# Router on un-normalised rows with stationary weights, and a mixture-of-experts loop that finishes one expert before the next

## The diff under test

Router: the raw halves of a row tile are transposed as soon as they are added, with no wait for the norm. The gain is multiplied into the router weights, the logits are made transposed, with the weights as the stationary operand (two accumulations of contraction chunks in the two halves of the output partitions), copied out, and folded and turned back by one more product with two stacked identities; the inverse root is applied to the logits. Rows for `h_dram` are gained on VectorE and scaled on ScalarE, which also issues their store. Tile 3's transposed rows get a home of their own, so `hT` is free once three tiles have their logits.

Loads: of the third expert's first three loads, gate now goes out ahead of the last two ring slots' waits, and down behind the logits of three tiles, ahead of up.

Experts: up to expert 4 the old order holds; from expert 5 on TensorE does gate and up, the next rows' transposition, hidden transposition and down of the same expert. The load of down e+3 stands behind gate and up e+3. GpSimd stores an output before it fetches the next rows. The wait for the down product of expert 29 ahead of the read-back is gone.

```diff
+        def pe_half(pe, l, t, h):
+            pe.wait_ge(o_ev.s, half_added(l, t, h))
...
+            for c in range(4):
+                i = nc.tensor.transpose(half_bank(l, t, h)[:, c * P:(c + 1) * P],
+                                        xv[:, t, HALF * h + c:HALF * (h + 1):4], ident)
+            i.then_inc(n_hp.s, 1)
...
+        def act_rows(act, A_, l, t):
+            act.wait_ge(q_ri.s, NT * l + t + 1)
+            act.wait_ge(q_g.s, 2 * NT * l + half_order(l, t, 1))
+            A_(nc.scalar.activation(hN[:, t, :], hN[:, t, :], ACT.Copy, scale=QRI[:, t:t + 1]), q_h)
+            act.wait_ge(q_h.s, NT * l + t + 1)
+            act.dma_start(h_dram[t * P:(t + 1) * P, :], hN[:, t, :]).then_inc(h_st, 16)
...
+        def dve_logits(dve, V, l, t):
+            dve.wait_ge(g_lgC.s, 4 * l + (2 if t == NT - 1 else 1))
+            V(nc.vector.scalar_tensor_tensor(rt("lg")[:, 36 * t:36 * t + 36], logits_home(t), QRI[:, t:t + 1],
+                                             rt("bias"), ALU.mult, ALU.add))
...
-        def pe_logits(pe, l, t):
...
-            for c in range(KC):
-                i = nc.tensor.matmul(bank[7][:, 36 * t:36 * t + 36], hT[:, c, t * P:(t + 1) * P], wr[:, c, :],
-                                     start=c == 0, stop=c == KC - 1)
+        def pe_logits(pe, l, t, h):
...
+            for j in range(2):
+                for part in range(2):
+                    c = 4 * h + 2 * part + j
+                    w = rt("wr_runs")[:, 36 * c:36 * c + 64]
+                    i = nc.tensor.matmul(lt_home(t)[64 * part:64 * part + 64, :], w, half_home(t, h)[:, 2 * part + j, :],
+                                         start=h + j == 0, stop=h + j == 2)
+        def pe_fold(pe, l, last):
+            pe.wait_ge(g_wle.s, 3 * l + 2 + last)
+            for t in (range(NT - 1, NT) if last else range(NT - 1)):
+                i = nc.tensor.matmul(logits_home(t), LTS[:, P * t:P * (t + 1)], rt("fold"), start=True, stop=True)
+            i.then_inc(g_lgC.s, 1)
...
+            def whole(e, par, c, turn=0, last=False):
+                gate_up(e, par, c, turn)
                 if not last:
-                    pe.wait_ge(xg_ld[o], x_count(e, par))
-                    pe.sem_inc(passed, 1)
-                    pe_x(o, e_xt)
...
-                if not first:
-                    down(e, par, c - 1, turn)
+                    next_rows(e, par)
+                hidden(e, par)
+                down(e, par, c, turn)
...
             for e in range(1, 5):
-                step(e, e % 2, e)
+                ahead(e)
+            hidden(4, 0)
...
+            down(4, 0, 4)
+            whole(5, 1, 5)
+            whole(6, 0, 6)
             with pe.Fori(0, (NE - 8) // 6) as i:
                 for c in range(7, 13):
-                    step(i * 6 + c, c % 2, c, i * 2)
+                    whole(i * 6 + c, c % 2, c, i * 2)
             n = overflow_count(pe, l)
-            step(NE - 1, 1, NE - 1, last=True)
-            pe.wait_ge(e_h, b0 + NE)
-            pe_ht(1, e_ht)
-            down(NE, 0, NE - 1)
+            whole(NE - 1, 1, NE - 1, last=True)
...
         def sp_moe(sp, l, frees, next_loads):
-            for free, slots in frees:
+            b2 = NE * l + 2
+            for n, (free, slots) in enumerate(frees):
+                if n == 2:
+                    if l == 0:
+                        sp.wait_ge(yr_tr.s, 4)
+                    sp.dma_start(W2[0], wg_v[b2]).then_inc(w2_in[0], 16)
                 free(sp)
...
-            sp.dma_start(W2[0], wg_v[b2]).then_inc(w2_in[0], 16)
+            sp.wait_ge(g_lt.s, NT * l + NT - 1)
+            sp.dma_start(W2[2], wd_v[b2]).then_inc(w2_in[2], 16)
             sp.wait_ge(h_st, 16 * NT * (l + 1) + 16)
-            sp.wait_ge(n_hp.s, 16 * (l + 1))
             sp.dma_start(W2[1], wu_v[b2]).then_inc(w2_in[1], 16)
-            sp.wait_ge(g_lg.s, l + 1)
-            sp.wait_ge(xg_ld[0], 16 * (NE // 2) * l + 16)
-            sp.dma_start(W2[2], wd_v[b2]).then_inc(w2_in[2], 16)
...
+            rows(4, 1)
             with sp.Fori(0, (NE - 8) // 6) as i:
                 for c in range(5, 11):
                     gate_up(i * 6 + c, c % 3)
-                    rows(i * 6 + (c - 1), (c - 1) % 3)
-            rows(NE - 4, (NE - 4) % 3)
-            sp.wait_ge(e_dn, b0 + NE - 2)
+                    rows(i * 6 + c, c % 3)
```

More of the change, by code:

```diff
@@ L197, in encoder @@
         passed = sem("wait_passed")
-        x_in = [sem(f"x_tile{t}_loaded") for t in range(NT)]
+        x_in = [sem(f"x_or_y_rows_of_tile{t}_loaded") for t in range(NT)]
         class Count:
@@ L309, in dve_norm_rows @@
                 dve.wait_ge(gn_in if n else id_in, 16 * n if n else 32)
[L310 to L318, removed]
+            V(nc.vector.scalar_tensor_tensor(hN[:, t, :], xv[:, t, :], ss[3], GN[:, :], ALU.mult, ALU.mult), n_h)
         def dve_norm_evacs(dve, V, n):
@@ L364, in hT_ready, with half_bank, half_home, half_order @@
             eng.wait_ge(n_ed.s, copied_dve(n, NT - 1))
+        DUMP = [cut(WK, 9216 + HALF * b, HALF) for b in range(2)]
+        HT3 = cut(WK, 10240, KC * P).rearrange("p (c n) -> p c n", c=KC)
+        def half_bank(l, t, h):
+            return bank[(2 * t + h) % 4 if l else t]
+        def half_home(t, h):
+            return (HT3 if t == NT - 1 else hT[:, :, t * P:(t + 1) * P])[:, 4 * h:4 * h + 4, :]
+        def half_order(l, t, h):
+            return 2 * t + h + 1 if l else NT * h + t + 1
@@ new lines, in half_added @@
+        def half_added(l, t, h):
+            if l == 0:
+                return NT * h + t + 1
+            return 2 * NT + (4 * t + 2 * (h + 1) if t < NT - 1 else 4 * (NT - 1) + h + 1)
+        def pe_half(pe, l, t, h):
+            pe.wait_ge(o_ev.s, half_added(l, t, h))
+            if l == 0 and h:
+                pe.wait_ge(n_ea.s, NT + t + 1)
+            if l and t >= 2:
+                pe.wait_ge(n_ed.s if h else n_ea.s, copied_dve(3, t - 2) if h else NT * 3 + t - 1)
+            for c in range(4):
+                i = nc.tensor.transpose(half_bank(l, t, h)[:, c * P:(c + 1) * P],
+                                        xv[:, t, HALF * h + c:HALF * (h + 1):4], ident)
+            i.then_inc(n_hp.s, 1)
@@ new lines, in act_half_square, with act_root @@
+        def act_half_square(act, A_, l, t, h):
+            act.wait_ge(o_ev.s, half_added(l, t, h))
+            n, i = 2 * l + 1, half_order(l, t, h)
+            if i > 2:
+                act.wait_ge(n_sq.s, NT * (n + n // 2) + i - 2)
+            A_(nc.scalar.activation(DUMP[i % 2], xv[:, t, HALF * h:HALF * (h + 1)], ACT.Square,
+                                    accum_out=QS[:, 2 * t + h:2 * t + h + 1]), n_sq)
+        def act_root(act, A_, l, t):
+            n = 2 * l + 1
+            act.wait_ge(n_ms.s, NT * n + t + 1)
+            act.wait_ge(n_sq.s, NT * (n + n // 2) + half_order(l, t, 1))
+            A_(nc.scalar.activation(QRT[:, t:t + 1], QS[:, 2 * t + 1:2 * t + 2], ACT.Sqrt, bias=QB[:, t:t + 1],
+                                    scale=1.0 / D), n_rt)
@@ new lines, in act_half_out @@
+        def act_half_out(act, A_, l, t):
+            act.wait_ge(n_hp.s, 8 * (2 * l + 1) + half_order(l, t, 0))
+            A_(nc.scalar.copy(half_home(t, 0), half_bank(l, t, 0)[:, :].rearrange("p (c n) -> p c n", c=4)), n_ea)
+        def act_rows(act, A_, l, t):
[4 more added lines that the diff above has]
+            act.dma_start(h_dram[t * P:(t + 1) * P, :], hN[:, t, :]).then_inc(h_st, 16)
@@ new lines, in dve_half_gain, with dve_half_mean @@
+        def dve_half_gain(dve, V, l, t, h):
+            x4, g4 = (a[:, HALF * h:HALF * (h + 1)].rearrange("p (q g c) -> p g q c", g=2, c=4) for a in (xv[:, t, :], GN[:, :]))
+            o = hN[:, t, :].rearrange("p (g q c) -> p g q c", g=2, c=4)[:, :, 64 * h:64 * h + 64, :]
+            if t + h == 0:
+                dve.wait_ge(gn_in, 16 * (2 * l + 1))
+            V(nc.vector.tensor_tensor(o, x4, g4, ALU.mult), q_g)
+        def dve_half_mean(dve, V, l, t):
+            n = 2 * l + 1
+            dve.wait_ge(n_sq.s, NT * (n + n // 2) + half_order(l, t, 0))
+            V(nc.vector.tensor_scalar(QB[:, t:t + 1], QS[:, 2 * t:2 * t + 1], 1.0 / D, 1e-6, ALU.mult, ALU.add), n_ms)
@@ new lines, in dve_inverse_root, with dve_half_out, lt_home @@
+        def dve_inverse_root(dve, V, l, t):
+            dve.wait_ge(n_rt.s, NT * (2 * l + 1) + t + 1)
+            V(nc.vector.reciprocal(QRI[:, t:t + 1], QRT[:, t:t + 1]), q_ri)
+            V.sync()
+        def dve_half_out(dve, V, l, t):
+            dve.wait_ge(n_hp.s, 8 * (2 * l + 1) + half_order(l, t, 1))
+            V(nc.vector.tensor_copy(half_home(t, 1), half_bank(l, t, 1)[:, :].rearrange("p (c n) -> p c n", c=4)), n_ed)
+        LTS = cut(WK, 11776, NT * P)
+        def lt_home(t):
+            return bank[0][:, 0:P] if t == NT - 1 else bank[7][:, P * t:P * (t + 1)]
@@ L387, in encoder @@
             rn += w
-        LD0 = 17856 - (KC * NGRP + NGRP * KC * EPG + NGRP + NE)
```

(275 more changed lines are left out.)

119 lines of the change are left out of this document (53 added, 66 removed).

## The program it belongs to

```python
def rms_norm(x, g):
    y = x * lax.rsqrt(jnp.mean(x * x, axis=-1, keepdims=True) + RMS_EPS)
    return y * g

for layer in range(2):
    x = x + mixer(rms_norm(x, norm_mix_g[layer]))
    t = rms_norm(x, norm_ffn_g[layer])            # 512 x 1024
    g_logit = t @ w_group + b_group               # 4 groups
    e_logit = t @ w_er[group] + b_er              # 8 experts in each
    expert, gate = top_2(e_logit in the best group) and their softmax weights
    for each expert e, with the rows xb routed to it:
        yb = (silu(xb @ w_gate[e]) * (xb @ w_up[e])) @ w_down[e]
    x = x + sum over the two experts of gate * yb
return rms_norm(x, norm_final_g)
```

## Baseline

| what | value |
|---|---|
| median of 3 runs | 1556.68 us (1551.08 to 1557.32) |
| the profiled execution, its own time | 1552.39 us |
| its span, first to last instruction | 1550.6 us |
| TensorE / VectorE / ScalarE busy | 89% / 34% / 16% of the span |
| bytes moved | 479.36 MB, mean 309 GB/s |
| mean granted TensorE clock | 0.971 |

### Profiler output for the unedited kernel

How to read it: one execution, slowest core, us unless ns; L and a number is a source line. 1 busy time by engine, 2 the same in 40 slices (tenths; PEclk the granted TensorE clock), 3 DMA queues, 4 the chain that set the end, 5 groups by cost and what they waited for, 6 DMA issues and landing times. The chain is left out here.

```text
span 1550.6 us, 19068 instructions
## 1 busy us (share of the span) xinstructions
PE 1383.1 (89%) x7123; PEld 667.2 (43%) x7123; DVE 530.7 (34%) x1252; ACT 245.9 (16%) x522; POOL 195.1 (13%) x362
## 2 busy tenths in 40 slices
PE   6999998999998888888889989999999888888886
PEld 3454584454333333333336548865333333333332
DVE  6999986252111111111123156635111110111015
ACT  3211121020110000000012145421000000000002
POOL 5300000011111111111100000001211111111100
PEclk9999999999999999999999999999999999999999
DMA  8313535369999999999997110188999999999996
GB/s 251 126 55 86 72 123 215 139 240 409 425 426 425 428 426 427 426 427 426 428 371 265 55 55 1 59 322 326 419 425 426 424 428 426 427 426 427 426 427 250
DMA packets 75309, 479.36 MB, mean 309 GB/s; under 512 B 16408, under 2 KB 23320, under 8 KB 49648
## 3 DMA queue, kind: packets, MB, share of 16 engines
q1 hardware_dynamic: 62672, 454.36, 72.3%
q0 software_dynamic: 11152, 19.27, 3.5%
q10 hardware_dynamic: 1424, 4.89, 0.8%
HBM read 468.01 MB, written 26.74 MB: 319 GB/s over the span
## 5 line engine op out<-in xcount | busy, mean ns | idle before, releaser
L718 PE MATMUL psum<-ring,work 128*64 128x512 f32 x704 | 334.1, 631 | 48.6 <-DMA ring<-in_moe_w_up 48.6
L719 PE MATMUL psum<-ring,work 128*64 128x512 f32 x704 | 334.5, 632 | 0.0
L912 DVE TENSOR_TENSOR work<-work,psum 64x512 f32<-64x512 f32 x64 | 44.1, 690 | 541.4 <-ACT work L870 541.3
L718 PEld LDWEIGHTS psum<-ring,work 128*64 128x64 f32 x704 | 98.9, 144 | 261.1 <-issue 220.5
L733 PE MATMUL psum<-ring,work 128*64 128x512 f32 x704 | 160.7, 598 | 31.1 <-DVE work L915 30.8
L718 PE MATMUL psum<-work 128*64 128x512 f32 x320 | 151.1, 628 | 25.3 <-DMA work<-in_moe_w_up 25.3
L870 ACT ACTIVATE work<-psum 64x512 f32<-64x512 f32 x64 | 37.8, 590 | 791.4 <-PE psum L719 791.4
L719 PE MATMUL psum<-work 128*64 128x512 f32 x320 | 151.4, 630 | 0.0
L918 DVE COPY work<-psum 128x512 f32<-128x512 f32 x60 | 41.5, 692 | 231.0 <-PE psum L733 231.0
L1823 PE MATMUL psum<-ring,hT 128*128 128x512 f32 x256 | 113.7, 601 | 0.0
L719 PEld LDWEIGHTS psum<-ring,work 128*64 128x64 f32 x704 | 99.1, 145 | 1.9
(11 more groups left out here) (387 smaller groups left out, 1607.7 us busy)
## 6 DMA issues: line engine op xcount, KB each, us to landing
ring<-in_moe_w_down SPq DMA_DIRECT2D x44, 2048.0 KB, 36.6
ring<-in_moe_w_gate SPq DMA_DIRECT2D x40, 2048.0 KB, 32.0
ring<-in_moe_w_up SPq DMA_DIRECT2D x40, 2048.0 KB, 36.5
work<-in_moe_w_gate SPq DMA_DIRECT2D x20, 2048.0 KB, 32.0
work<-in_moe_w_up SPq DMA_DIRECT2D x20, 2048.0 KB, 36.5
hT<-in_moe_w_down SPq DMA_DIRECT2D x20, 2048.0 KB, 36.8
ring<-in_hyb_w_in SPq DMA_DIRECT2D x5, 2048.0 KB, 8.8
ring<-in_moe_w_gate SPq DMA_DIRECT2D x8, 1024.0 KB, 8.0
```

The source lines that it names most:

```text
L718: nc.tensor.matmul(bank[2 + b][0:BLK, :], x, g[:, c, :], start=c == 0, stop=c == KC - 1)
L719: i = nc.tensor.matmul(bank[2 + b][BLK:P, :], x, u[:, c, :], start=c == 0, stop=c == KC - 1)
L912: nc.vector.tensor_tensor(HD[b], AA[b], bank[2 + b][BLK:P, :], ALU.mult).then_inc(done, 1)
```

## Measured

The edit hardly moved the run time (+0.45%).

The changed kernel takes 1559.89 us in the median of 12 runs (1557.93 to 1565.19), the kernel before 1552.72 us in 12 runs beside it: a ratio of 1.0045 (95% interval 1.0033 to 1.0057), 7.2 us slower. The profiled execution spans 1557.8 us, against 1550.6 us.

The account below looks back on a forecast made before the run. The DMA engines were taken to bound the expert stages at 427 GB/s; two layers of 6 us from the shorter router, nothing from loop or stage end, and something kept back gave 1544.5 us, range 1535 to 1554.

Parts of the forecast that it names:

- what counts is when the router lets expert 0 start: Start of each expert stage: the stage ends a fixed stream of loads after expert 0 gives its slots back.
- whose 10.4 us did stay: Router, from its first operation to the lists: 10.4 us, forecast to stay unchanged.
- this costs roughly nothing: End of each expert stage: a merge about 3 us later, offset by waiting adds and earlier output read-back.
- where 3 us were forecast: End of the stage: last gate and up start one 2 MB load later, so the merge comes about 3 us later.
- the slack that was to swallow it: Behind the merge's start: the adds wait 3.9 us there in the kernel before.
- The path from last add to router: From the start of the last add to the first router operation: 9.9 us before, about 5.5 us after, an estimate.
- The 1.5 to 2 us that cheaper logits were to give: Ahead of the last product: cheaper logits and fewer waits there should give another 1.5 to 2 us.
- The later store: Store of the last rows: about a microsecond later, perhaps eating some of the gain where the gather waits for it.
- The loop stayed with the DMA engines: Expert loop: TensorE's 13.65 us an expert stays under the loads' 14.7 us, so the loop gains nothing.
- The rival for a slower kernel: Expert loop: serial wait at lowered clock makes TensorE the bound, 15.2 us an expert, 1571 us; slower by over 0.5%: 0.12.
- with something kept back: Whole kernel: an unstated part of the two layers' 6 us each was held back in reaching 1544.5 us.
- the 12 us that the prediction had given the router: Router in both layers: the shorter path and cheaper logits save 6 to 6.5 us a layer, counted as two times 6.

## Looking back

### Why the prediction was wrong

The prediction was 1544.5 us, 8 us below the kernel before; the changed kernel takes 1559.9 us, 7.2 us above it. Two steps failed, and both are about what waits next once a stretch gets shorter.

The main cause is that the first gather of rows now meets a 2 MB load. The step that failed is "what counts is when the router lets expert 0 start", as the sum carried it out: it stopped at the lists, whose 10.4 us did stay (10.0 us in layer 1), and took the rows' gather behind them for a constant, but for a store that comes a little later. Until now the third expert's up load, 2 MB, went out 6.9 us (layer 0) and 5.8 us (layer 1) ahead of the first gather, and its down load waited until that gather had landed. With the shorter router the gather catches up with the up load: the stored rows release both, and they go out 1.4 us apart. From the gather's issue to TensorE's first use of the rows it is then 7.1 and 7.0 us, not 3.0 and 4.1 us, and after 4.5 and 5.7 us without work TensorE runs the first products of the first expert at its lower level of 1.2 GHz (granted clock 0.50 from 344.5 to 350 us; one transposition of the rows 1.13 us, not 0.75 us). The lists are ready 15.1 us after the last add, not 21.3 and 20.3 us, and yet expert 0's first slot comes back 32.3 and 32.6 us after it, not 31.2 and 31.1 us. With only the up load held back until the gather has landed, the gather took 3.0 and 2.8 us, the clock stayed up, the first slots came back 26.2 and 26.3 us after the last add, and the kernel took 1547.5 us, 12.4 us less than the changed one. With the gather left late and the wait filled with products whose results nobody uses it took 1555.5 us: some 4 of the 12 us are the clock's.

The Trainium skill, "DMA: Bandwidth & Descriptors", section "Queues, rings and completion order", says that each DMA engine takes the queues that have work for it in turn, a whole packet at a time. The trace agrees where several queues move bytes at once: from 330 to 333 us of the changed kernel three of them start 49, 48 and 54 packets of data by its DMA records. The gather's delay looks different: its first rows move 4.4 us after its issue, when 110 of the load's 128 packets have started; with the load held back they move 1.8 us after it. So 2.6 of its 4.1 us of delay lie ahead of its first bytes. That the load causes the delay is shown by holding it back; why the gather's bytes wait for nearly all of it stays open.

The second failed step is "this costs roughly nothing", said of the end of each expert stage. Its first half held: the last gate and up start behind one more 2 MB load, and the last down began 3.3 us (layer 0) and 3.5 us (layer 1) later after the first returned slot, where 3 us were forecast. But the slack that was to swallow it, 3.9 us between the merge's start and the add, was not there to be had: where the add waits for nothing but the merge it begins 2.0 us behind the merge's start, and the second add waits for the merge again. From the merge of layer 1 to the end it was 19.9 us, not 21.2 us, but 19.9 us also with the expert order of before put back, so these 1.4 us are not the order's. On top came the serial wait at the lower clock: the last down of layer 1 took 5.2 us, not 3.65 us, so that the merge came 5.1 us later after the first returned slot there and 3.3 us later in layer 0. With the expert order of before put back alone the kernel took 1551.4 us, 8.5 us less than the changed one.

The Trainium skill, "TensorE: Matmul & The Clock Gate", section "Part 1: The HAM clock gate (the "warmup" mystery)", says that the engine's clock has two levels, full and half, and that recent activity decides between them. The trace agrees: behind the 4.5 us without work, gate and up products of expert 0 start 0.85 us apart (348.15 and 349.00 us), later ones 0.43 us apart.

The other steps, point by point. The path from last add to router, forecast to fall from 9.9 to 5.5 us, fell to 5.0 us. The 1.5 to 2 us that cheaper logits were to give ahead of the last product show in layer 1: from the last add of a merged tile in layer 0 to the last add ahead of layer 1's router it was 216.0 us before and 213.7 to 214.1 us in the five kernels with the new router. In layer 0 they do not show: the last add began at 318.3 us before and at 318.5 to 321.2 us in those five. The later store, reckoned at about a microsecond, did hold the gather up: GpSimd began with it 1.1 us (layer 0) and 2.4 us (layer 1) behind the start of the lists' last operation, against 0.5 and 0.4 us before.

The loop stayed with the DMA engines, as forecast: 427 GB/s, and TensorE still waits for weights. The rival for a slower kernel, a loop bound by TensorE's serial wait at a lowered clock, 15.2 us an expert, did not come about there; only the last round of layer 1, from gate and up of one expert to those of the next, came to 15.2 us without a wait for weights between. The forecast and this rival do not start from the same time: 12 us less "with something kept back" gives 1544.5 us from the profiled execution's 1552.4 us, with 4 us kept back, while the rival's 1571 us is reckoned from the 1556.7 us of three runs, from which 1544.5 us keeps back nothing. Twelve runs gave 1552.7 us.

With both losses taken out, up load behind the gather and the expert order of before, the kernel took 1539.2 us, 13.4 us below the kernel before: the 12 us that the prediction had given the router are real. Against them stand 12.4 us for the late gather and 8.5 us for the expert order.

### What to carry to other kernels

When a chain of small operations is made shorter, carry the sum on to the event that the bottleneck waits for, and look at what else is released by the same event: here a 2 MB load that only the third expert needs went out just ahead of the few rows for which everything waited. Here one more wait put the load that was not urgent behind the urgent one, and that gave 12.4 us. In a stage that is bound by its loads, as both expert stages are here, the order of work counted only at the end: count how many loads lie between the last one needed for the long piece of work and the end of the stream, and read the slack behind it from the next wait too.

### What the runs showed of the hardware

A gather of at most 256 KB (128 half rows of 2 KB) from GpSimd's queue took 2.8 to 3.0 us from issue to use with no large load, or only the last of one, in flight, and 7.0 to 7.3 us behind a 2 MB load that went out 1.3 to 1.4 us ahead of it; the load's bytes alone take 4.9 us at 427 GB/s, an estimate from the loop's rate.

TensorE's clock can also fall behind waits that are short: in layer 1 of the changed kernel waits of 1.57 us and 0.52 us, with a 0.66 us transposition between them, stood ahead of the last down, and it took 5.22 us. The waits alone do not decide it: in layer 0 of the same execution the same waits stood ahead of a last down of 3.65 us. In the three profiled kernels with the new expert order four of the six last downs took 5.2 to 5.4 us, in the three with the old order none of six.

In the kernel before, the lower clock fell mostly into gate and up: mean product of gate and up 631 ns, of down 598 ns. In the changed kernel the page has it the other way round, 597 and 670 ns:

```profile
L812 PE MATMUL psum<-ring,work 128*64 128x512 f32 x704 | 312.4, 597 | 25.6 <-DMA ring<-in_moe_w_up 25.3
L813 PE MATMUL psum<-ring,work 128*64 128x512 f32 x704 | 312.7, 597 | 0.0
L827 PE MATMUL psum<-ring,work 128*64 128x512 f32 x704 | 184.1, 670 | 28.2 <-DVE work L1017 26.8
```

In the loop neither shows in the time, as both kernels move 427 GB/s there, but the last down has nothing behind it that could hide it.
